# Hybrid recurrent layer step: the first stage transposes x once, spreads the token scales by matmul, and gives GpSimd a scaled tile and the first two weights' low parts

## What was changed

- VectorE no longer scales the blocks. It takes the reciprocal over a 128 x 128 tile in which each token's value is repeated 128 times (`token_rows`, tile `rbt`). TensorE multiplies it with the identity, so that every partition holds the 128 tokens' scales (`spread`); VectorE copies spreads 1 and 2 into `bcs`, ScalarE spreads 0 and 3.
- x is transposed once, unscaled. All 8 groups of `raw_rows` stand ahead of the first product, in banks of their own except groups 4 and 5. VectorE multiplies each group by `bcs` into `xn` in SBUF (`normal`), from where ScalarE and VectorE take columns (`low_column`); block 0 is multiplied by GpSimd, from `xstg`.
- The late columns are gone, and so are the raw transposes behind the products. The copies `x_copy(4)` to `x_copy(7)` stay where they were; `x_copy(3)` goes behind the low columns, and the second product waits for it.
- ScalarE makes the first weight's high part in two halves. GpSimd makes the first weight's low part in two halves, and the second weight's whole. The very first half load has a semaphore of its own.

The core of the diff:

```diff
-            for n in range(4):
-                raw_rows(n)
-                if n in (1, 2):
-                    keep_busy(1)
+            def spread(i):
+                pe.wait_ge(x_rows, i + 1)
+                if i in (1, 2):
+                    pe.wait_ge((spread_copied, x_scale)[i - 1], (1, 2)[i - 1])
+                if i == 3:
+                    pe.wait_ge(x_scale, 3)
+                pe.matmul(spread_bank(i), rbt[:, i, :], ident, start=True, stop=True).then_inc(x_spread, 1)
...
-                        product("A", 0, 0, 0, 0, range(2), 0, xah, xal, last=False, wait_unit=False,
-                                chunk_wait=columns_split)
-                        late_columns()
-                        product("A", 0, 0, 0, 0, range(2, DC), 2, xah, xal, first=False, wait_unit=False,
-                                chunk_wait=columns_split)
+                        product("A", 0, 0, 0, 0, C8, 0, xah, xal, wait_unit=False, chunk_wait=columns_split)
                     else:
+                        if it == 0 and k == 1:
+                            pe.wait_ge(x_copied, 4)
                         product("A", k, it, k % 2, k, C8, 0, xah, xal)
-                    if it == 0:
-                        raw_rows(k + 4)
...
+            act.wait_ge(x_first, 1)
             for j in range(DC):
-                act.wait_ge(x_tile, j + 1)
-                act.activation(xah[:, j, 0:NT], x_bank(j), ACT.Copy,
+                act.wait_ge(x_norm, (4, 4, 5, 5, 7, 7, 7, 7)[j])
+                act.activation(xah[:, j, 0:NT], xn[:, j, :], ACT.Copy,
                                scale=vc[:, 8 + j:9 + j]).then_inc(xa_hi, 1)
...
+            def token_rows(i):
+                dve.wait_ge(x_root, i + 2)
+                dve.reciprocal(rbt[:, i, :], ssx[:, i:i + 1].broadcast_to([128, 128])).then_inc(x_rows, 1)
+
+            def normal(i, n, j0, j1):
+                dve.wait_ge(x_raw, 2 * i + n + 1)
+                dst = xn[:, 4 * n + j0:4 * n + j1, i * 128:(i + 1) * 128]
+                dve.tensor_tensor(dst, raw_bank(2 * i + n)[:, j0 * 128:j1 * 128].rearrange("p (a b) -> p a b", b=128),
+                                  bcs[:, i, :].unsqueeze(1).broadcast_to([128, j1 - j0, 128]),
+                                  MUL).then_inc(x_norm, 1)
+
+            def low_column(j):
+                dve.wait_ge(xa_hi, j + 1 + (j > 0))
+                dve.scalar_tensor_tensor(xal[:, j, 0:NT], xn[:, j, :], vc[:, 8 + j:9 + j],
+                                         xah[:, j, 0:NT].bitcast(fp), MUL, SUB).then_inc(xa_lo, 1)
...
+            pool.wait_ge(x_copied, 2)
+            pool.wait_ge(spread_copied, 1)
+            pool.tensor_tensor(xn[:, :, 0:128], xstg[:, :, 0:128],
+                               bcs[:, 0, :].unsqueeze(1).broadcast_to([128, DC, 128]),
+                               MUL).then_inc(x_first, 1)
+            for h in range(2):
+                cols = slice(h * 512, h * 512 + 512)
+                pool.wait_ge(hi_ready if h else hi_half, 1)
+                pool.tensor_tensor(wlo[0][:, cols], raw[0][:, cols], whi[0][:, cols].bitcast(fp), SUB)\
+                    .then_inc(lo_ready if h else lo_half, 1)
+            pool.wait_ge(hi_ready, 2)
+            pool.wait_ge(lo_ready, 3)
+            pool.tensor_tensor(wlo[1][:, 0:1024], raw[1][:, 0:1024], whi[1][:, 0:1024].bitcast(fp), SUB)\
+                .then_inc(lo_ready, 1)
```

More of the change, by code:

```diff
@@ L260, in hybrid_layer @@
         lo_ready = sem("lo_ready")
+        raw_half = sem("raw_half")
+        hi_half = sem("hi_half")
         lo_half = sem("lo_half")
@@ L503, in _, with keep_busy @@
             C8 = range(DC)
-            def keep_busy(n):
+            def keep_busy(n, bank=ob):
                 for _ in range(n):
-                    pe.matmul(acc[0][:, 0, 0:128], ones128[:], ones1024[:], start=True, stop=True)
+                    pe.matmul(bank[:, 0:128], ones128[:], ones1024[:], start=True, stop=True)
             pe.wait_ge(set_up, 2)
@@ L562, in _ @@
-            pe.wait_ge(misc_free, 3)
-            for i in range(NCH):
-                mm = x_columns(i, 5)
-            mm.then_inc(x_tile, 1)
-            keep_busy(5)
-            def late_columns():
-                for j in range(6, DC):
-                    pe.wait_ge(xa_lo, j - 6 + 2)
-                    for i in range(NCH):
-                        mm = x_columns(i, j)
-                    mm.then_inc(x_tile, 1)
+            pe.matmul(acc[0][:, 1, 64:64 + NS], ones1024[0:NS, :], dg[0:NS, 0:NS],
+                      start=True, stop=True).then_inc(misc_full, 1)
@@ new lines, in _ @@
+            spread(0)
+            raw_rows(2)
+            raw_rows(3)
+            keep_busy(2)
+            spread(1)
+            raw_rows(4)
+            raw_rows(5)
+            pe.wait_ge(vec_loaded, 16 * 9)
+            pe.wait_ge(misc_free, 2)
+            pe.transpose(acc[0][:, 1, 72:120], vrow[0:48, 0, :], ident[0:48, 0:48])
+            pe.transpose(acc[0][:, 1, 120:208], vrow[0:88, 1, :], ident[0:88, 0:88]).then_inc(misc_full, 1)
+            raw_rows(6)
+            raw_rows(7)
+            spread(2)
@@ L576, in _ @@
+            pe.wait_ge(misc_free, 3)
+            keep_busy(4, acc[0][:, 1, :])
+            spread(3)
+            keep_busy(6, acc[0][:, 1, :])
+            pe.sem_inc(lv_full, 8)
             pe.sem_inc(v_full, 1)
@@ L1238, in _ @@
             dve.sem_inc(lo_ready, 2)
+            for b in range(2):
+                dve.sem_inc(lv_free[b], 4)
             for first in (*acc_free, rot_done, f_done, merged, o_free, ah_lo, mix_lo, ac_lo, h_new):
@@ L1295, in _ @@
                               MUL).then_inc(xs_ready, 1)
-            def first_lo(h):
-                cols = slice(h * 512, h * 512 + 512)
-                dve.wait_ge(hi_ready, 1)
-                dve.tensor_tensor(wlo[0][:, cols], raw[0][:, cols], whi[0][:, cols].bitcast(fp), SUB)\
-                    .then_inc(lo_ready if h else lo_half, 1)
-            first_lo(0)
-            dve.wait_ge(xa_hi, 1)
-            dve.tensor_tensor(xal[:, :, NT:TT], xsm[:], xah[:, :, NT:TT].bitcast(fp), SUB).then_inc(xa_lo, 1)
-            for j in range(DC):
-                dve.wait_ge(xa_hi, j + 2)
-                dve.scalar_tensor_tensor(xal[:, j, 0:NT], x_bank(j), vc[:, 8 + j:9 + j],
-                                         xah[:, j, 0:NT].bitcast(fp), MUL, SUB).then_inc(xa_lo, 1)
-                if j == 1:
-                    first_lo(1)
+            dve.wait_ge(spread_copied, 2)
+            normal(3, 0, 0, 2)
+            normal(3, 0, 2, 4)
+            low_column(0)
+            dve.wait_ge(xa_hi, 2)
+            dve.tensor_tensor(xal[:, :, NT:TT], xsm[:], xah[:, :, NT:TT].bitcast(fp), SUB).then_inc(xa_lo, 1)
+            normal(2, 1, 0, 4)
+            normal(3, 1, 0, 4)
+            for j in range(1, DC):
+                low_column(j)
+            x_copy(3)
             step(dve.tensor_tensor(lbt[:, 0, :], vc[:, 0:4], vc[:, 4:8], ALU.max))
@@ L1324, in _ @@
                     done("A", k, it)
+                    if it == 0 and k == 0:
+                        dve.wait_ge(lo_ready, 4)
                     ahead("A", k, it, "V" if it else None)
```

137 lines of the change are left out of this document (72 added, 65 removed).

## The program it belongs to

```python
def _rmsnorm(x, g):
    xf = x.astype(jnp.float32)
    xf = xf * lax.rsqrt(jnp.mean(xf * xf, axis=-1, keepdims=True) + EPS)
    return (xf * g.astype(jnp.float32)).astype(x.dtype)

def _layer(h, p, ...):
    xn = _rmsnorm(h, g_mix)
    u = xn @ w_in                      # 1024 x 6144
    hq, hf, hi, hg, rq, rk, rv, rg, ga, gb = jnp.split(u, split_idx, axis=-1)
    ...                                # HGRN2 recurrence (hq, hf, hi, hg), retention (rq, rk, rv, rg)
    mixed = jax.nn.sigmoid(ga) * y_hg + jax.nn.sigmoid(gb) * y_ret
    h = h + mixed @ w_out
    ...                                # ConvFFN (2816 wide), per-layer input embedding, final norm
```

## Where the time went without the edit

| | |
|---|---|
| median of 3 runs | 921.77 us (921.39 to 922.09) |
| the profiled execution's own time | 921.26 us |
| its span, first to last instruction | 919.5 us |
| granted TensorE clock, mean | 0.995 |
| busy: TensorE, VectorE, ScalarE, GpSimd | 99%, 57%, 40%, 26% |

### Profiler output for the unedited kernel

One profiled execution on the slowest core, in us unless ns is written; L12 is line 12 of the kernel. 1 busy time (PEld: TensorE's weight loads), 2 busy tenths in 40 slices (PEclk: granted clock), 3 DMA queues, 4 the chain that ended last, 5 costly groups with the idle time before them and its releaser, 6 DMA issues.

```text
span 919.5 us, 21173 instructions
## 1 busy us (share of the span) xinstructions
PE 908.8 (99%) x8080; PEld 897.4 (98%) x8080; DVE 527.5 (57%) x635; ACT 368.4 (40%) x506; POOL 235.3 (26%) x289
## 2 busy tenths in 40 slices
PE   9999999999999999999999999999999999999995
PEld 9999999999999999999999999999999999999995
DVE  6432278787765566665576666666666433435654
ACT  7223446646454565223353333333333222213433
POOL 0006087687111100004621111111111121213441
PEclk9999999999999999999999999999999999999998
DMA  7332534233255443633323333333333333332312
GB/s 227 105 93 84 180 93 104 57 94 100 61 135 147 127 122 109 199 119 100 92 70 93 92 91 91 91 91 91 91 91 108 96 94 94 94 93 69 105 34 94
DMA packets 176474, 94.75 MB, mean 103 GB/s; under 512 B 17889, under 2 KB 174961, under 8 KB 176017
## 3 DMA queue, kind: packets, MB, share of 16 engines
q1 hardware_dynamic: 149698, 80.61, 29.5%
q10 hardware_dynamic: 26736, 13.60, 5.5%
HBM read 86.25 MB, written 8.03 MB: 103 GB/s over the span
## 4 chain that ended last, share of the span: by engine, by line
PE 98%; DVE 1%; DMA 0%; ACT 0%; ACTq 0%; issue 0%; DVEq 0%
PE acc L496 87%; PE lvb L634 1%; PE lvb L496 1%; PE lvb L527 1%; PE mb L742 0%; PE mb L695 0%; PE ob L670 0%; PE lvb L630 0%; PE acc L508 0%; PE mb L725 0%; PE ob L721 0%; PE lvb L706 0%; PE ob L720 0%; PE ob L665 0%; PE lvb L580 0%; PE mb L683 0%
## 5 line engine op out<-in xcount | busy, mean ns | idle before, releaser
L886 ACT ACTIVATE whi<-raw 128x1024 fp32r<-128x1024 f32 (+2 forms) x132 | 146.8, 1112 | 366.5 <-PE acc L496 365.8
L1247 DVE TENSOR_TENSOR wlo<-raw,whi 128x1024 fp32r<-128x1024 f32 (+2 forms) x131 | 197.5, 1508 | 155.7 <-ACT whi L886 155.7
L496 PE MATMUL acc<-xah,whi 128*128 128x260 f32 x896 | 185.5, 288 | 0.0
L496 PE MATMUL acc<-xah,wlo 128*128 128x260 f32 x896 | 180.3, 283 | 0.0
L496 PE MATMUL acc<-xal,whi 128*128 128x260 f32 x896 | 179.9, 282 | 0.0
L496 PE MATMUL acc<-xbh,whi 128*128 128x260 f32 x816 | 165.0, 283 | 0.0
L496 PE MATMUL acc<-xbh,wlo 128*128 128x260 f32 x816 | 164.4, 283 | 0.0
L496 PE MATMUL acc<-xbl,whi 128*128 128x260 f32 x816 | 164.2, 283 | 0.0
L496 PEld LDWEIGHTS acc<-xah,whi 128*128 128x128 f32 x896 | 137.9, 188 | 1.8
L496 PEld LDWEIGHTS acc<-xal,whi 128*128 128x128 f32 x896 | 137.9, 188 | 0.0
L496 PEld LDWEIGHTS acc<-xah,wlo 128*128 128x128 f32 x896 | 137.9, 188 | 0.0
(11 more groups left out here) (302 smaller groups left out, 1165.2 us busy)
## 6 DMA issues: line engine op xcount, KB each, us to landing
raw<-in_w_in SPq DMA_DIRECT2D x96, 256.0 KB, 3.1
raw<-in_w_up SPq DMA_DIRECT2D x88, 256.0 KB, 3.1
raw<-in_w_down SPq DMA_DIRECT2D x16, 384.0 KB, 3.3
raw<-in_w_down SPq DMA_DIRECT2D x16, 320.0 KB, 3.7
raw<-in_w_out SPq DMA_DIRECT2D x16, 256.0 KB, 3.1
raw<-in_w_ple_gate SPq DMA_DIRECT2D x8, 512.0 KB, 3.6
x_transposed<-xstg SPq DMA_DIRECT2D x1, 2080.0 KB, 7.6
hT<-x_transposed ACTq DMA_DIRECT2D x1, 2080.0 KB, 9.0
```

What stands on the lines that cost most here:

```text
L496: mm = pe.matmul(sums[:, b, 0:HT], wt[slot][:, w], xx[:, c, b * HT:(b + 1) * HT], start=first and i == 0 and q == 0, stop=last and i == n ...
L886: act.activation(whi[k % 2][:, 0:n], raw[k % 2][:, 0:n], ACT.Copy).then_inc(hi_ready, 1)
L1247: dve.tensor_tensor(wlo[k % 2][:, 0:n], raw[k % 2][:, 0:n], whi[k % 2][:, 0:n].bitcast(fp), SUB).then_inc(lo_ready, 1)
```

## On the chip

The edit hardly moved the run time (+0.34%).

The changed kernel takes 924.88 us (median of 6 runs, 924.03 to 926.13), the kernel before 921.62 us in the runs beside it (6 runs, 921.26 to 922.09). The ratio is 1.0034, with an interval of 1.0024 to 1.0043: slower by 3.3 us, beyond the 0.2% that can be told from no change. Run again later, the same kernel took 925.39 us against 921.60, ratio 1.0040 (1.0027 to 1.0053). Forecast were 924.6 and 922.7 to 926.8.

A forecast was written before the change was run, and what follows sets the result against it. TensorE, busy 99%, was taken as the bound, with no slack after the first product. Second product 3.9 us later less 1.05 gives 2.85 on 921.26, 924.1; the median lies 0.5 higher: 924.6, range 922.7 to 926.8.

The forecast's parts named there:

- Nothing behind the start absorbs a shift: From TensorE's first product on, any added delay is paid in full; only one wait, 0.8 us, near the end.
- What TensorE saves: Removing late columns saves 0.79 us and four groups of raw transposes 0.35 each, 1.40; total 2.2.
- Reciprocals: Four VectorE reciprocals over 128 columns ahead of the first product: 0.95 us each, 3.48 in the series.
- The start, 17.5: TensorE's first product starts at 17.5 us, 2.5 later than 15.04, set by VectorE's series and its waits.
- two waits, 0.3 each: In VectorE's series ahead of the first product: waits for the second and third spread from TensorE, 0.3 us each.
- cheap reciprocals' rival: Reciprocals ahead of the first product cost 0.29 us each, start about 15.5, time 921.2; chance 0.08.
- the collision: Before the second product, GpSimd's weight low part takes turns with VectorE's last low columns: start 26.0 instead of 24.5.
- The wait behind column 0, 1.15: In the first product, TensorE waits 1.15 us after column 0 for VectorE's low part of column 1.
- The slow clock: Rival: TensorE's clock falls before the first product, four columns at 1.46 not 0.73; 1.4 us more, 926.0; chance 0.12.
- GpSimd blocking instructions with one SBUF input: Rival: GpSimd also blocks such VectorE instructions, delaying the first product's start by 2 or 3 us more, 927; chance 0.08.
- The sum: Second product 3.9 us later, less 1.05 for three raw-transpose groups behind it: 2.85 us more in total.

The follow-up runs named there:

- before_late_start: The kernel before with one unused 512-column reciprocal on VectorE ahead of the first low columns: 925.17 us, ratio 1.0043.
- before_no_late_raw: The kernel before without the 16 raw transposes behind products A0 to A3 (output wrong, a price only): 920.51 us, ratio 0.9979.
- cheap_scale: The changed kernel, but each token's reciprocal is taken once (128 x 1) and then copied to the 128-wide tile: 925.51 us, ratio 1.0038.
- all_four: The changed kernel with once-taken reciprocals, second spread ahead of raw rows 2 and 3, more fillers, and second weight's low part on VectorE: 923.94 us.
- changed_again: The changed kernel run once more without an edit, with a second profile: 925.39 us, ratio 1.0040.
- before_gpsimd_low: The kernel before with GpSimd making the second weight's low part: 921.53 us, ratio 1.0005.
- warm_fill: The changed kernel with 12 instead of 6 fillers ahead of the first product and 3 between its first and second column: 924.56 us, ratio 1.0032.
- low_on_vector: The changed kernel, but VectorE makes the second weight's low part behind its raw copy: 924.73 us, ratio 1.0031.

## Afterwards

### Why the forecast came out as it did

- **Nothing behind the start absorbs a shift: right.** before_late_start shows it alone, and the changed kernel's shift is constant from the fifth product on (3.59).
- **What TensorE saves: right, a little small.** The raw groups were put at 0.35 each; the step between products fell by 0.42. The missing 0.07 is the first pair behind such a group: the pair at 22.13 in the kernel before is followed by the next at 22.45, 0.32 later and not 0.24. The three groups behind the second product are worth 1.24 (4.83 less 3.59), not 1.05. The late columns cost about 0.9 rather than 0.79 for the same reason: the pair behind them, at 17.35, is followed at 17.68. In before_no_late_raw 6.73 lie between the products, with the late columns and without a raw group, and the eight columns alone take 5.76; 0.08 of this difference of 0.97 is the first pair behind the fillers, which the changed kernel has too.
- **Reciprocals: right in size, wrong in their place in the sum.** They take 0.95. The estimate from the repeat count of 8 in the Trainium skill, VectorE: DVE Perf Modes, section First, the fixed hardware budget, was 1.1 to 1.2 us; the trace doesn't agree with that estimate. But I added all four to a series without slack, and cheap_scale shows that most of this price lies beside waits.
- **The start, 17.5: the step that was mis-sized.** It was 18.62 and 17.91 in two profiles, 12.34 and 11.25 behind the first reciprocal, where the forecast had 10.9 (17.5 less 6.6). The term that failed is "two waits, 0.3 each". The wait for the second spread alone is 1.35 and 0.62, because the spread stands behind 8 raw transposes and four fillers at TensorE's slow early pace; over the nine profiles with this spread it ranges from 0.50 to 1.89. The slow pace was in the earlier trace rows, and I used it for a rival only, not for the start. The wait for the third spread, the other 0.3, is nil in both profiles; 0.27 in the first is a wait for the second block's square root, and 0.21 there is one for the fourth spread, which the forecast had called hidden. The cheap reciprocals' rival (921.2) falls for the same reason: in cheap_scale and all_four, which have them, the start was 18.98 and 17.97, not near 15.5. That rival's sum also left out the collision of 1.5, though cheaper reciprocals don't remove it.
- **The wait behind column 0, 1.15: right** within 0.2. The two columns' starts lie 1.77 apart in both profiles (18.62 and 20.39), 1.04 more than the 0.73 of a column; 0.8 of it is shown as the wait.
- **The collision, 1.5: happens, but not always.** changed_again has it as described (wait of 1.50, 8.68 between the products). The first profile has the other order, in which GpSimd waits. That the two take turns, where both have two SBUF inputs, held in all five profiles with this instruction. The step failed in taking one order of the two for certain, and in GpSimd's duration, 2.4 (before_gpsimd_low) and not 1.90. The forecast's 1.5 was counted from products without any wait for the second weight; counted so, from 6.94, it costs 1.74 in changed_again and 1.24 in the other order (8.18 in warm_fill and cheap_scale). Against low_on_vector, which has a wait of its own, it is 1.00 or 0.50.
- **The slow clock: happens too, and not always.** It was given 0.12 with 1.4 us on top of the collision. In the first profile it stood in the collision's place and cost 0.24 more than GpSimd alone (8.42 against 8.18). Of the five profiles with the changed kernel's own fillers it is the only one.
- **GpSimd blocking instructions with one SBUF input: not those on the path.** The last low column of before_gpsimd_low, with its other input in PSUM, stays at 0.73 beside GpSimd, and so does the fourth reciprocal at 14.47 in the first profile, at 0.95. But one copy from SBUF to SBUF was held up, 0.87 for 0.23 in all_four, so the rival isn't wrong for every such instruction. The loss of 2 to 3 us that it stood for didn't come.
- **The sum.** Forecast: 2.5 + 1.15 + 1.5 - 0.79 - 1.40, with the rounding in its text 2.85. The first profile: second product 4.91 later, less 1.24, is 3.67 (the shift settles at 3.59); measured medians +3.3 and +3.8. The terms of the first profile add up: 3.58 for the start, 1.04 behind column 0, 1.6 for the clock, less 0.9 for the late columns and 0.42 for the first raw group, is 4.9. Against the forecast the start adds 1.1 (0.4 in changed_again), and 0.3 of it comes back because TensorE saved more than was forecast. That the total lies so near also owes something to luck: in the first profile a term I had left for a rival took the place of one I had forecast, at nearly the same size (1.6 for 1.5).

What stays open: what makes the clock fall in one execution and not in the next with equal idle times; who goes first where GpSimd and VectorE both want SBUF; what moves TensorE's full pace from 9 us in one execution to 14 in another, and what the fillers ahead of the second spread cost; and why the median of warm_fill isn't higher, though its profile, the slowest of its runs, has a shift of 4.97.

### What to carry to other kernels

Work that is moved ahead of the first product of a kernel whose TensorE never waits again is paid in full, so sum the path to that product first and count each hand-over (VectorE to TensorE and back) at the pace and with the queue that TensorE has at that moment, not as a small fixed cost. Where two delays end at about the same time (a slow clock beside GpSimd's low part, a reciprocal beside the arrival of its input), taking away one gains only the difference; warm_fill, whose profile has no slow clock, gained 0.24 of its 1.6, and its median alone would have called the clock harmless. A single profile shows one of several orders: before an effect below 1 us is called the cause, look at a second execution.

### What the runs showed of the hardware

- GpSimd's subtraction of 1024 columns from fp32 into fp32r takes 2.40, one multiply of the same size 1.90, and its multiply of the first stage, also 1024 columns, 2.37. The size alone doesn't give the time.
- GpSimd and VectorE instructions with two SBUF inputs take turns as wholes: 1.76 and 1.97 for a VectorE instruction of 4 columns that takes 0.15 by itself, 2.86 for a low column of 0.75, 3.27 for a GpSimd instruction of 2.4. The Trainium skill, GPSIMD Engine Reference, section Specifications, says that GpSimd's interfaces to SBUF are shared with VectorE and that VectorE instructions with two SBUF inputs contend for them; the trace agrees, and adds that either side can be the one that waits.
- Beside GpSimd a VectorE reciprocal from SBUF kept its 0.95 and a low column with one input in PSUM its 0.73, but a copy of 128 columns from SBUF to SBUF took 0.87 instead of 0.23.
- TensorE reached its full pace at about 8.9 us in changed_again, at about 10.4 in the first profile and at about 14 in warm_fill (its eight transposes at 12.08 took 1.91), with a granted clock of 1.00 in the rows throughout. Without fillers the granted clock was at 0.50 from 16 us on, behind idle times of 1.49 and into one of 2.66 with a single spread between them; in the profile of before_late_start, where dense work stood ahead, it stayed up through an idle time of 2.47. In the first profile it fell behind 1.32 and 0.81, and behind the same two it stayed up in changed_again.
